# VectorE scales by the root and adds to x two tiles at a time at the joins and the tail

## The chip, the cores and the metric

The kernel runs on one core of one Trainium2 chip. Engines that matter here: TensorE (PE, with its weight loads PEld), VectorE (DVE), ScalarE (ACT) and the DMA queue that SyncE (SP) issues. The metric is device time in microseconds (us) of one execution; three runs of the kernel before gave a median of 2545.05.

## The reference

The reference runs five residual stages on x of 512 tokens by 1024 features: two layers of a mixer (convolution, retention, gated linear attention) and a feed-forward stage, then a second block of feed-forward, attention, feed-forward. Each stage normalises what goes in and what comes out, and adds the latter to x:

```python
x = x + rms_norm(m, norm_mix_post[layer])   # m: output of the mixer
h = rms_norm(x, norm_ffn_pre[layer])        # input of the next stage
f = swiglu(h, w_ffn_gate[layer], w_ffn_up[layer], w_ffn_down[layer])
x = x + rms_norm(f, norm_ffn_post[layer])
```

where `rms_norm(y, w) = y * rsqrt(mean(y*y) + eps) * w` over the 1024 features. The place where one stage's output is scaled and added to x, and the next stage's input is made of it, is called a join. The program has seven such places: three behind a mixer or the attention (mixer joins), three behind a feed-forward stage with a stage to follow (feed-forward joins), and the last feed-forward stage, behind which x goes out (the tail).

## The kernel before, in words

Activations lie transposed: eight tiles of 128 features by 512 tokens. Every product of full precision is made as three products of a high and a low part (lines 516 to 518), so of each weight block ACT makes `w_hi` (L745) and DVE `w_lo` (L749, the *split*), and of each input tile ACT makes `u_hi = x * gain` (L759) and DVE `u_lo = x * gain - u_hi` (L847, `dve_low`). PE takes a tile only when its `u_lo` is there.

Order is written out by hand for each engine; engines meet at semaphores that count. A join goes in two halves of 256 tokens, so that PE still computes the second half of the old stage while the first half is scaled. For each half PE sums the squares over the features, ACT makes the root in two steps (logarithm L791, exponential L794), and DVE runs `dve_half`. It takes the tiles in the order 6, 7, 0, 1, ..., 5 (`K_ORDER`). For the tile at step i it does three things:

- scaling: `out * r` in place (L918), or, where the tile has only just left PE and still lies in its bank (a *late* tile), bank * gain * r (L915). Behind a mixer both of the first two tiles are late, behind a feed-forward stage the second alone, in two pieces;
- addition: `x + out` (L927), which raises `x_ready` by one; ACT waits for that with its `u_hi`;
- `dve_low`, which waits for `u_hi`.

The loop keeps a fixed stagger: at step i the scaling of tile i, the addition of tile i-1, the `dve_low` of tile i-2. At given steps it also makes the `w_lo` of a weight block of the next stage (`splits`): behind the fourth `u_lo` the third block's, and in a feed-forward join behind the second `u_lo` the second block's. In half 1 ACT also squares each tile of x (L761); behind the eighth `u_lo` DVE splits one more block (L749) and adds the squares up (`dve_squares`, L867 to L871).

PE's side of it is `pe_first`, with three weight blocks of the next stage: in half 0 tiles 1 to 4 with the first two blocks, then the same tiles with the third, then the sums for the second root (`pe_sums_half`, L636 to L642), then tiles 5 to 8 with the three blocks; then half 1, tile by tile with the three blocks. Each tile with each block is a group of three products of 256 columns. Behind it comes the fourth block with 512 columns a product, and in its midst the sums of the squares (L628).

In the tail there is no next stage, so no `u_lo` and no splits. SP sends each tile's half out when `x_ready` has counted it:

```python
for i in range(2 * KD):
    k, cols = K_ORDER[i % KD], token_half(i // KD)
    sp.wait_ge(x_ready.sem, x_ready.upto(7, i + 1))
    sp.dma_start(dram["out"][:, k, cols], x[:, k, cols]).then_inc(stored, 16)
```

Of the kernel before, what the change touches and what calls it, by code (L numbers as in the profile page):

```python
# [26 lines left out]
ALU = mybir.AluOpType  # L27
# [4 lines left out]
P = 128  # L32
# [3 lines left out]
KD = D // P  # L36
# [17 lines left out]
TH = T // 2  # L54
LAG = 2
K_ORDER = (6, 7, 0, 1, 2, 3, 4, 5)
# [162 lines left out]
def build(nc, dram):  # L219
    ctx = ExitStack()  # L220
    with ctx:
# [3 lines left out]
        def place(name, shape, dt=F32, offset=None):  # L225
            size = 4 * math.prod(shape[1:])
            if offset is None:
                offset = top[0]
                top[0] += (size + 31) // 32 * 32
                assert top[0] <= nc.sbuf_usable_end, name  # L230
            return nc.alloc_sbuf_tensor_at(name, shape, dt, offset=offset)

        x_at = top[0]
        x = place("x", [P, KD, T])
# [13 lines left out]
        r = place("r", [P, T])  # L248
# [137 lines left out]
        def ev(name, per, credit=0):  # L386
            return Event(sem(name), per, credit)


        x_ready = ev("x_ready", 2 * KD)  # L390
# [6 lines left out]
        t_done = ev("t_done", 2 * (KD - 1))  # L397
# [109 lines left out]
        def token_half(hf):  # L507
            return slice(hf * TH, (hf + 1) * TH)
# [238 lines left out]
        def dve_split(dve, bl, p):  # L747
            dve.wait_ge(hi_split, bl.n(p) + 1)
            nc.vector.tensor_tensor(w_lo[:, bl.slot(p), :], raw[:, bl.raw(p), :],  # L749
                                    w_hi[:, bl.slot(p), :].bitcast(F32), ALU.subtract).then_inc(lo_split, 1)  # L750
# [93 lines left out]
        def dve_low(dve, s, gains, hf, i):  # L844
            cols, k = token_half(hf), K_ORDER[i]
            dve.wait_ge(u_hi_ev.sem, u_hi_ev.upto(s, hf * KD + i + 1))
            nc.vector.scalar_tensor_tensor(u_lo[:, k, cols], x[:, k, cols], gains[:, k:k + 1],  # L847
                                           u_hi[:, k, cols].bitcast(F32), ALU.mult, ALU.subtract).then_inc(u_lo_ev.sem, 1)
# [56 lines left out]
        def dve_half(dve, s, hf, out, gains, next_gains, late, splits):  # L905


            cols, scaled, seen = token_half(hf), {}, 0
            for i in range(KD + LAG):
                if i < KD:  # L910
                    k = K_ORDER[i]
                    if k in late:
                        pieces, free, n = late[k]
                        for bank, to, root in pieces(out[:, k, cols], r[:, cols]):
                            ins = nc.vector.scalar_tensor_tensor(to, bank, gains[:, k:k + 1], root, ALU.mult, ALU.mult)  # L915
                    else:
                        free = None
                        ins = nc.vector.tensor_tensor(out[:, k, cols], out[:, k, cols], r[:, cols], ALU.mult)  # L918
                    if free is None:
                        seen += 1  # L920
                        free, n = t_done.sem, t_done.upto(s, hf * (KD - 1) + seen)
                    scaled[i] = (free, n)
                    ins.then_inc(free, 1)
                if 1 <= i <= KD:
                    k = K_ORDER[i - 1]
                    dve.wait_ge(*scaled[i - 1])
                    nc.vector.tensor_tensor(x[:, k, cols], x[:, k, cols], out[:, k, cols], ALU.add).then_inc(x_ready.sem, 1)  # L927
                if i >= LAG and next_gains is not None:
                    dve_low(dve, s + 1, next_gains, hf, i - LAG)
                    if i in splits:  # L930
                        dve_split(dve, *splits[i])

        def dve_join_ffn(dve, s, f, bl, ou, gains, out, next_gains):

            p, more = 3 * KD, next_gains is not None
            if more:
                dve_split(dve, bl, p)
            dve_last_square(dve, s, KD - 1)
            use = result(ou, KD - 2)
            dve.wait_ge(use.drained, use.n + 2)  # L940
            use = result(ou, KD - 1)
            dve.wait_ge(r_done.sem, r_done.upto(s, 2))
            dve_half(dve, s, 0, out, gains, next_gains, {KD - 1: (down_pieces(use.mem), use.drained, use.n + 2)},
                     {3: (bl, p + 1), 5: (bl, p + 2)})
            dve.wait_ge(r_done.sem, r_done.upto(s, 3))
            dve_half(dve, s, 1, out, gains, next_gains, {KD - 1: (down_pieces(ps[LATE_BANK]), late_out.sem, late_out.upto(f, 1))}, {})
            if more:
                dve_split(dve, bl, p + 3)
                dve_squares(dve, s + 1)

        def dve_join_mix(dve, s, bl, p, ou, e, gains, out, next_gains):

            dve_split(dve, bl, p + KD + 1)
            if s % 2 == 0 and s < 4:
                dve.wait_ge(x_back, 16 * (s // 2 + 1))
            dve_last_square(dve, s, KD - 2)
            use = result(ou, e + KD - 3)
            dve.wait_ge(use.drained, use.n + 2)
            for hf in range(2):
                use = result(ou, e + KD - 2 + hf)  # L960
                late = {KD - 2: (half_pieces(use.mem[:, 0:TH]), None, 0), KD - 1: (half_pieces(use.mem[:, TH:T]), use.drained, use.n + 2)}
                dve.wait_ge(r_done.sem, r_done.upto(s, 2 + hf))
                dve_half(dve, s, hf, out, gains, next_gains, late, {5: (bl, p + KD + 2)} if hf == 0 else {})
            dve_split(dve, bl, p + KD + 3)
            dve_squares(dve, s + 1)
# [2371 lines left out]
```

## Time and profile before

| what | value |
|---|---|
| median of 3 runs | 2545.05 us (2544.9 to 2545.85) |
| the profiled execution's own time | 2544.92 us |
| its span | 2543.1 us |
| PE busy | 2521.9 us, 99% of the span |
| DVE busy | 1913.1 us, 75% |
| ACT busy | 1327.0 us, 52% |
| mean granted TensorE clock | 0.999 |
| chain that ended last | PE 89%, DVE 7%, ACT 2%, issue 2% |

The times come from one profiled execution. The span is the time from its first to its last instruction in the trace. A row of a timeline gives start and length in us, the engine, the line, the operation, what it writes and reads, how many like instructions are merged (x1, x2), and in brackets the idle time of the engine ahead of it with what ended it. An instruction can start a little before the one ahead of it has ended, so lengths of neighbours overlap. The span's share of an engine is an average over many stages; a join takes some 25 us of the 2543.

### The profile page before, as it was taken

The page shows a single profiled execution, that of the slowest core. Times are in us where ns is not written, and L with a number is a line of the kernel's source. Part 1 is how long each engine was busy: PE and PEld are TensorE (multiplying, and loading weights), DVE is VectorE, ACT ScalarE, POOL GpSimd, SP SyncE. Part 2 cuts the span into 40 slices and gives each one's busy share as a digit, 9 for nine tenths or more (in the row PEclk, how much of TensorE's full clock was granted, in tenths as well). Part 3 has the DMA queues.
Part 4 walks back from the last instruction along what each step waited for, and adds up shares of the span by engine and source line. Part 5 has one row for each costly group of instructions (what it writes and reads, how often), then busy time and mean ns, then how long its engine had stood idle before and what let it go on. Part 6 is the DMA issues. An engine that isn't in the chain of part 4 may idle for free.

```text
span 2543.1 us, 42132 instructions
## 1 busy us (share of the span) xinstructions
PE 2521.9 (99%) x17164; PEld 2323.9 (91%) x17164; DVE 1913.1 (75%) x2699; ACT 1327.0 (52%) x2008; POOL 56.6 (2%) x59
## 2 busy tenths in 40 slices
PE   9999999999999999999999999999999999999998
PEld 8888999999989888899999998999989877999987
DVE  6956888699954795688778994598954798698954
ACT  5345645566643534654465563455633467556631
POOL 0021000000000003000000000000000000000000
PEclk9999999999999999999999999999999999999999
DMA  4242332333333324233333333233333430233332
GB/s 158 82 113 88 124 109 84 119 124 108 107 114 94 116 83 133 66 125 106 121 106 116 108 98 114 79 125 116 99 114 104 117 104 2 75 125 114 100 111 83
DMA packets 77217, 266.25 MB, mean 105 GB/s; under 512 B 9600, under 2 KB 12032, under 8 KB 76128
## 3 DMA queue, kind: packets, MB, share of 16 engines
q1 hardware_dynamic: 71136, 254.87, 32.5%
q10 hardware_dynamic: 5888, 8.68, 1.3%
q8 instruction: 137, 2.24, 0.4%
q14 instruction: 56, 0.46, 0.1%
HBM read 251.71 MB, written 4.19 MB: 101 GB/s over the span
## 4 chain that ended last, share of the span: by engine, by line
PE 89%; DVE 7%; ACT 2%; issue 2%; DMA 0%; ACTq 0%; DVEq 0%; SPq 0%
PE bank L516 27%; PE bank L517 27%; PE bank L518 27%; DVE w_lo L749 1%; PE bank L2132 1%; PE bank L2110 1%; PE bank L2096 1%; DVE lev_q L2596 1%; PE bank L1859 1%; ACT w_hi L745 0%; DVE lev_k L2597 0%; DVE c_a L2647 0%; DVE u_lo L847 0%; DVE x L927 0%; PE bank L1843 0%
## 5 line engine op out<-in xcount | busy, mean ns | idle before, releaser
L516 PE MATMUL bank<-u_hi,w_hi 128*128 128x256 f32 (+1 forms) x2352 | 739.7, 315 | 4.2 <-DVE w_lo L749 2.2
L518 PE MATMUL bank<-u_hi,w_lo 128*128 128x256 f32 (+1 forms) x2352 | 728.4, 310 | 0.0
L517 PE MATMUL bank<-u_lo,w_hi 128*128 128x256 f32 (+1 forms) x2352 | 728.4, 310 | 0.0
L749 DVE TENSOR_TENSOR w_lo<-raw,w_hi 128x1024 fp32r<-128x1024 f32 x250 | 310.8, 1247 | 304.2 <-ACT w_hi L745 304.0
L516 PEld LDWEIGHTS bank<-u_hi,w_hi 128*128 128x128 f32 x2352 | 449.1, 191 | 33.8 <-DVE w_lo L749 6.3
L517 PEld LDWEIGHTS bank<-u_lo,w_hi 128*128 128x128 f32 x2352 | 449.2, 191 | 22.9 <-issue 2.4
L518 PEld LDWEIGHTS bank<-u_hi,w_lo 128*128 128x128 f32 x2352 | 449.2, 191 | 21.1
L745 ACT ACTIVATE w_hi<-raw 128x1024 fp32r<-128x1024 f32 x250 | 262.8, 1053 | 306.6 <-PE bank L518 216.0
L517 PE MATMUL bank<-cm,w_hi 128*128 128x256 f32 x1152 | 316.8, 275 | 0.0
L516 PE MATMUL bank<-cm,w_hi 128*128 128x256 f32 x1152 | 316.8, 275 | 0.0
L518 PE MATMUL bank<-cm,w_lo 128*128 128x256 f32 x1152 | 316.8, 275 | 0.0
L516 PE MATMUL bank<-hid_hi,w_hi 128*128 128x512 f32 (+1 forms) x792 | 282.6, 357 | 0.0
L517 PE MATMUL bank<-hid_lo,w_hi 128*128 128x512 f32 (+1 forms) x792 | 281.9, 356 | 0.0
L518 PE MATMUL bank<-hid_hi,w_lo 128*128 128x512 f32 (+1 forms) x792 | 281.9, 356 | 0.0
L1096 ACT ACTIVATE w_hi<-rx 128x1024 fp32r<-128x1024 f32 x144 | 153.7, 1068 | 174.3 <-PE bank L518 85.3
L518 PEld LDWEIGHTS bank<-cm,w_lo 128*128 128x128 f32 x1152 | 221.2, 192 | 0.0
L516 PEld LDWEIGHTS bank<-cm,w_hi 128*128 128x128 f32 x1152 | 221.2, 192 | 0.0
L517 PEld LDWEIGHTS bank<-cm,w_hi 128*128 128x128 f32 x1152 | 221.2, 192 | 0.0
L1300 DVE TENSOR_TENSOR w_lo<-rx,w_hi 128x1024 fp32r<-128x1024 f32 x144 | 175.2, 1217 | 49.6 <-ACT w_hi L1096 49.6
L517 PEld LDWEIGHTS bank<-hid_lo,w_hi 128*128 128x128 f32 x792 | 150.2, 190 | 16.7
L518 PEld LDWEIGHTS bank<-hid_hi,w_lo 128*128 128x128 f32 x792 | 150.2, 190 | 16.6
L516 PEld LDWEIGHTS bank<-hid_hi,w_hi 128*128 128x128 f32 x792 | 150.2, 190 | 16.5
(361 smaller groups left out, 4358.8 us busy)
## 6 DMA issues: line engine op xcount, KB each, us to landing
raw<-in_weights SPq DMA_DIRECT2D x314, 512.0 KB, 3.5
rx<-in_weights SPq DMA_DIRECT2D x72, 512.0 KB, 3.5
xr<-in_weights SPq DMA_DIRECT2D x48, 512.0 KB, 3.6
raw<-in_weights SPq DMA_DIRECT2D x32, 384.0 KB, 3.1
rot_s<-rot_in ACTq DMA_DIRECT2D x32, 128.0 KB, 2.4
q_s<-q_in ACTq DMA_DIRECT2D x52, 64.0 KB, 3.3
x<-in_x SPq DMA_DIRECT2D x4, 512.0 KB, 6.6
ret_mask<-in_ret_mask SPq DMA_DIRECT2D x2, 1024.0 KB, 6.3
```

Source lines behind the costliest of these rows:

```text
L516: nc.tensor.matmul(out, st_hi, mv_hi, start=first, stop=False, skip_group_check=onto)
L517: nc.tensor.matmul(out, st_hi, mv_lo, start=False, stop=False, skip_group_check=onto)
L518: return nc.tensor.matmul(out, st_lo, mv_hi, start=False, stop=last, skip_group_check=onto)
L745: nc.scalar.activation(w_hi[:, bl.slot(p), :], raw[:, bl.raw(p), :], ACT.Copy).then_inc(hi_split, 1)
L749: nc.vector.tensor_tensor(w_lo[:, bl.slot(p), :], raw[:, bl.raw(p), :], w_hi[:, bl.slot(p), :].bitcast(F32), ALU.subtract).then_inc(lo_spl ...
L1096: nc.scalar.activation(w_hi[:, bl.slot(p), :], st_weights(bl, f, j, i), ACT.Copy).then_inc(hi_split, 1)
L1300: nc.vector.tensor_tensor(w_lo[:, bl.slot(p), :], st_weights(bl, f, j, i), w_hi[:, bl.slot(p), :].bitcast(F32), ALU.subtract).then_inc(lo_ ...
L1859: return nc.tensor.matmul(use.mem[:, tok(qt, n)], g_v[:, kt, tok(h)], s, start=first, stop=last)
L2096: mm = nc.tensor.matmul(ps[ou.bank(E_SCORE + 2 * p + h)][:, :], q[rows, tok(it)], k[rows, :], start=n == 0, stop=n == 2)
L2110: mm = nc.tensor.transpose(use.mem[:, tok(j)], prob[:, u % 4, tok(j)], ident_c)
L2132: mm = nc.tensor.matmul(use.mem[head_rows(h), tok(it)], v[:, j, c:c + HD], prob_t[:, (2 * p + h) % 4, tok(j)], start=j == 0, stop=j == TT - 1)
L2596: nc.vector.tensor_tensor(to, right(g_q[rows, :, :]), right(lev_e[rows, :, :]), ALU.mult)
```

## The change

Both kernels do the same arithmetic on the same elements. `dve_half` no longer runs a loop with a fixed stagger. The first two tiles are scaled and added one by one as before. The other six go in pairs of neighbouring tiles (0 and 1, 2 and 3, 4 and 5): one instruction scales both by the root, which is repeated for the second tile (`scale_two`), and one adds both to x and raises `x_ready` by two. So a half has five scalings and five additions where it had eight and eight. `dve_low` and the splits stay single, and a split still stands behind the same `dve_low`. The list at the end sets the new order, for the joins and the tail alike.

```diff
@@ -906,29 +906,61 @@
 
 
             cols, scaled, seen = token_half(hf), {}, 0
-            for i in range(KD + LAG):
-                if i < KD:
-                    k = K_ORDER[i]
-                    if k in late:
-                        pieces, free, n = late[k]
-                        for bank, to, root in pieces(out[:, k, cols], r[:, cols]):
-                            ins = nc.vector.scalar_tensor_tensor(to, bank, gains[:, k:k + 1], root, ALU.mult, ALU.mult)
-                    else:
-                        free = None
-                        ins = nc.vector.tensor_tensor(out[:, k, cols], out[:, k, cols], r[:, cols], ALU.mult)
-                    if free is None:
-                        seen += 1
-                        free, n = t_done.sem, t_done.upto(s, hf * (KD - 1) + seen)
-                    scaled[i] = (free, n)
-                    ins.then_inc(free, 1)
-                if 1 <= i <= KD:
-                    k = K_ORDER[i - 1]
-                    dve.wait_ge(*scaled[i - 1])
-                    nc.vector.tensor_tensor(x[:, k, cols], x[:, k, cols], out[:, k, cols], ALU.add).then_inc(x_ready.sem, 1)
-                if i >= LAG and next_gains is not None:
-                    dve_low(dve, s + 1, next_gains, hf, i - LAG)
-                    if i in splits:
-                        dve_split(dve, *splits[i])
+
+            def scale(i):
+
+                nonlocal seen
+                k = K_ORDER[i]
+                if k in late:
+                    pieces, free, n = late[k]
+                    for bank, to, root in pieces(out[:, k, cols], r[:, cols]):
+                        ins = nc.vector.scalar_tensor_tensor(to, bank, gains[:, k:k + 1], root, ALU.mult, ALU.mult)
+                else:
+                    free = None
+                    ins = nc.vector.tensor_tensor(out[:, k, cols], out[:, k, cols], r[:, cols], ALU.mult)
+                if free is None:
+                    seen += 1
+                    free, n = t_done.sem, t_done.upto(s, hf * (KD - 1) + seen)
+                scaled[i] = (free, n)
+                ins.then_inc(free, 1)
+
+            def scale_two(i):
+
+                nonlocal seen
+                k = K_ORDER[i]
+                roots = r[:, cols].rearrange("p (o n) -> p o n", o=1).to_broadcast([P, 2, TH])
+                seen += 2
+                scaled[i] = (t_done.sem, t_done.upto(s, hf * (KD - 1) + seen))
+                nc.vector.tensor_tensor(out[:, k:k + 2, cols], out[:, k:k + 2, cols], roots, ALU.mult).then_inc(t_done.sem, 2)
+
+            def add(i, n=1):
+
+                k = K_ORDER[i]
+                dve.wait_ge(*scaled[i])
+                nc.vector.tensor_tensor(x[:, k:k + n, cols], x[:, k:k + n, cols], out[:, k:k + n, cols], ALU.add).then_inc(x_ready.sem, n)
+
+            def low(i):
+
+                if next_gains is not None:
+                    dve_low(dve, s + 1, next_gains, hf, i)
+                    if i + LAG in splits:
+                        dve_split(dve, *splits[i + LAG])
+            scale(0)
+            scale(1)
+            add(0)
+            scale_two(2)
+            add(1)
+            low(0)
+            scale_two(4)
+            low(1)
+            add(2, 2)
+            scale_two(6)
+            low(2)
+            add(4, 2)
+            low(3)
+            add(6, 2)
+            for i in range(4, KD):
+                low(i)
 
         def dve_join_ffn(dve, s, f, bl, ou, gains, out, next_gains):
```

In the rows of order below, L918 and L920 scale one tile, L934 scales two, L927 and L940 add one or two, L847 is `dve_low`, L749 a split.

DVE, half 0 of the first mixer join, before: from the addition of the second tile to the split of the third block.

```order
L927 TENSOR_TENSOR x<-x,mix_out 128x256
L847 SCALAR_TENSOR_TENSOR u_lo<-x,par,u_hi 128x256
L918 TENSOR_TENSOR mix_out<-mix_out,r 128x256
L927 TENSOR_TENSOR x<-x,mix_out 128x256
L847 SCALAR_TENSOR_TENSOR u_lo<-x,par,u_hi 128x256
L918 TENSOR_TENSOR mix_out<-mix_out,r 128x256
L927 TENSOR_TENSOR x<-x,mix_out 128x256
L847 SCALAR_TENSOR_TENSOR u_lo<-x,par,u_hi 128x256
L918 TENSOR_TENSOR mix_out<-mix_out,r 128x256
L927 TENSOR_TENSOR x<-x,mix_out 128x256
L847 SCALAR_TENSOR_TENSOR u_lo<-x,par,u_hi 128x256
L749 TENSOR_TENSOR w_lo<-raw,w_hi 128x1024
```

The same stretch after:

```order
L940 TENSOR_TENSOR x<-x,mix_out 128x256
L847 SCALAR_TENSOR_TENSOR u_lo<-x,par,u_hi 128x256
L934 TENSOR_TENSOR mix_out<-mix_out,r 128x2x256
L847 SCALAR_TENSOR_TENSOR u_lo<-x,par,u_hi 128x256
L940 TENSOR_TENSOR x<-x,mix_out 128x2x256
L934 TENSOR_TENSOR mix_out<-mix_out,r 128x2x256
L847 SCALAR_TENSOR_TENSOR u_lo<-x,par,u_hi 128x256
L940 TENSOR_TENSOR x<-x,mix_out 128x2x256
L847 SCALAR_TENSOR_TENSOR u_lo<-x,par,u_hi 128x256
L749 TENSOR_TENSOR w_lo<-raw,w_hi 128x1024
```

Between the first `u_lo` and the split stood three scalings and three additions of one tile; now two and two stand there, of two tiles each. The scalings of the last two tiles, which stood behind the split, are now ahead of the third `u_lo`, and the sixth tile's addition, also behind the split before, is ahead of the fourth. Counted from the start of the half, six scalings and five additions stood ahead of the fourth `u_lo`; now all eight tiles are scaled and six are added there.

DVE, half 0 of the first feed-forward join, before: from the first `u_lo` to the third block's split.

```order
L847 SCALAR_TENSOR_TENSOR u_lo<-x,par,u_hi 128x256
L918 TENSOR_TENSOR ffn_out<-ffn_out,r 128x256
L927 TENSOR_TENSOR x<-x,ffn_out 128x256
L847 SCALAR_TENSOR_TENSOR u_lo<-x,par,u_hi 128x256
L749 TENSOR_TENSOR w_lo<-raw,w_hi 128x1024
L918 TENSOR_TENSOR ffn_out<-ffn_out,r 128x256
L927 TENSOR_TENSOR x<-x,ffn_out 128x256
L847 SCALAR_TENSOR_TENSOR u_lo<-x,par,u_hi 128x256
L918 TENSOR_TENSOR ffn_out<-ffn_out,r 128x256
L927 TENSOR_TENSOR x<-x,ffn_out 128x256
L847 SCALAR_TENSOR_TENSOR u_lo<-x,par,u_hi 128x256
L749 TENSOR_TENSOR w_lo<-raw,w_hi 128x1024
```

The same stretch after:

```order
L847 SCALAR_TENSOR_TENSOR u_lo<-x,par,u_hi 128x256
L934 TENSOR_TENSOR ffn_out<-ffn_out,r 128x2x256
L847 SCALAR_TENSOR_TENSOR u_lo<-x,par,u_hi 128x256
L749 TENSOR_TENSOR w_lo<-raw,w_hi 128x1024
L940 TENSOR_TENSOR x<-x,ffn_out 128x2x256
L934 TENSOR_TENSOR ffn_out<-ffn_out,r 128x2x256
L847 SCALAR_TENSOR_TENSOR u_lo<-x,par,u_hi 128x256
L940 TENSOR_TENSOR x<-x,ffn_out 128x2x256
L847 SCALAR_TENSOR_TENSOR u_lo<-x,par,u_hi 128x256
L749 TENSOR_TENSOR w_lo<-raw,w_hi 128x1024
```

The fifth and sixth tile are now scaled ahead of the second `u_lo`, the last two ahead of the third; the third tile's addition, which stood ahead of the second `u_lo` and the first split, now stands behind both.

DVE, the end of the program (half 1 of the tail), before:

```order
L918 TENSOR_TENSOR ffn_out<-ffn_out,r 128x256
L927 TENSOR_TENSOR x<-x,ffn_out 128x256
L918 TENSOR_TENSOR ffn_out<-ffn_out,r 128x256
L927 TENSOR_TENSOR x<-x,ffn_out 128x256
L918 TENSOR_TENSOR ffn_out<-ffn_out,r 128x256
L927 TENSOR_TENSOR x<-x,ffn_out 128x256
L918 TENSOR_TENSOR ffn_out<-ffn_out,r 128x256
L927 TENSOR_TENSOR x<-x,ffn_out 128x256
L918 TENSOR_TENSOR ffn_out<-ffn_out,r 128x256
L927 TENSOR_TENSOR x<-x,ffn_out 128x256 x2
```

The same after:

```order
L917 SCALAR_TENSOR_TENSOR ffn_out<-bank,par_65,r 128x128 x2
L940 TENSOR_TENSOR x<-x,ffn_out 128x256
L934 TENSOR_TENSOR ffn_out<-ffn_out,r 128x2x256
L940 TENSOR_TENSOR x<-x,ffn_out 128x256
L934 TENSOR_TENSOR ffn_out<-ffn_out,r 128x2x256
L940 TENSOR_TENSOR x<-x,ffn_out 128x2x256
L934 TENSOR_TENSOR ffn_out<-ffn_out,r 128x2x256
L940 TENSOR_TENSOR x<-x,ffn_out 128x2x256 x2
```

The twelve instructions that scaled and added the last six tiles are six, and the last one adds two tiles.

## Rows read from the trace of the kernel before

**Rows 1.** Busy time of each engine, from the page (us, share, instructions).

```profile
PE 2521.9 (99%) x17164; PEld 2323.9 (91%) x17164; DVE 1913.1 (75%) x2699; ACT 1327.0 (52%) x2008; POOL 56.6 (2%) x59
```

**Rows 2.** DVE timeline, first mixer join, first half (start, length, engine, operation, idle).

```profile
485.53 0.88 DVE L915 SCALAR_TENSOR_TENSOR mix_out<-bank,par,r 128x256 f32<-128x256 f32 x2 [5.19 <-ACT r L794]
...
488.66 0.49 DVE L847 SCALAR_TENSOR_TENSOR u_lo<-x,par,u_hi 128x256 fp32r<-128x256 f32 x1 [0.19 <-ACT u_hi L759]
...
490.80 0.48 DVE L847 SCALAR_TENSOR_TENSOR u_lo<-x,par,u_hi 128x256 fp32r<-128x256 f32 x1
491.20 1.22 DVE L749 TENSOR_TENSOR w_lo<-raw,w_hi 128x1024 fp32r<-128x1024 f32 x1
```

**Rows 3.** Timeline of PE, first mixer join, where the third block begins.

```profile
492.47 0.38 PE L516 MATMUL bank<-u_hi,w_hi 128*128 128x256 f32 x1 [0.20 <-DVE w_lo L749]
```

**Rows 4.** Timeline of PE, first mixer join, end of the second half and after.

```profile
507.16 0.28 PE L518 MATMUL bank<-u_hi,w_lo 128*128 128x256 f32 x1
507.27 0.38 PE L516 MATMUL bank<-u_hi,w_hi 128*128 128x512 f32 x1
...
511.15 1.24 PE L628 MATMUL bank<-acc,sq_consts 128*128 128x512 f32 x2
```

**Rows 5.** Timeline of DVE, first feed-forward join, both halves.

```profile
815.94 0.48 DVE L847 SCALAR_TENSOR_TENSOR u_lo<-x,par,u_hi 128x256 fp32r<-128x256 f32 x1 [0.35 <-ACT u_hi L759]
...
820.68 1.22 DVE L749 TENSOR_TENSOR w_lo<-raw,w_hi 128x1024 fp32r<-128x1024 f32 x1
...
825.65 0.42 DVE L918 TENSOR_TENSOR ffn_out<-ffn_out,r 128x256 f32<-128x256 f32 x1 [0.23 <-ACT r L794]
...
826.51 0.42 DVE L927 TENSOR_TENSOR x<-x,ffn_out 128x256 f32<-128x256 f32 x1
...
834.43 0.49 DVE L847 SCALAR_TENSOR_TENSOR u_lo<-x,par,u_hi 128x256 fp32r<-128x256 f32 x1 [0.37 <-ACT u_hi L759]
```

**Rows 6.** Timeline of PE, first feed-forward join.

```profile
821.95 0.38 PE L516 MATMUL bank<-u_hi,w_hi 128*128 128x256 f32 x1 [0.20 <-DVE w_lo L749]
...
823.82 0.59 PE L642 MATMUL bank<-scratch,sq_consts 128*128 128x256 f32 x2
...
836.50 0.38 PE L516 MATMUL bank<-u_hi,w_hi 128*128 128x512 f32 x1
...
840.46 0.67 PE L628 MATMUL bank<-acc,sq_consts 128*128 128x512 f32 x1
```

**Rows 7.** DVE timeline, second half of the tail, first and last instructions.

```profile
2535.21 0.42 DVE L918 TENSOR_TENSOR ffn_out<-ffn_out,r 128x256 f32<-128x256 f32 x1 [1.83 <-ACT r L794]
...
2540.09 0.75 DVE L927 TENSOR_TENSOR x<-x,ffn_out 128x256 f32<-128x256 f32 x2
```

**Rows 8.** Timeline of SP, the last two output transfers (start, length of the issue).

```profile
2540.53 0.33 SPq L1768 DMA_DIRECT2D out<-x  x1
2540.91 0.43 SPq L1768 DMA_DIRECT2D out<-x  x1
```

**Rows 9.** Line L2911: DVE over two half tiles, one operand repeated (ns).

```profile
L2911 DVE TENSOR_TENSOR gated_s<-gated_s,r x12: 691/692/695, 294.5 to 1250.1; 128x512 f32<-128x512 f32 x12
```

**Rows 10.** Timeline of ACT, first mixer join, second half.

```profile
495.41 0.38 ACT L791 ACTIVATE r<-bank 128x256 f32<-128x256 f32 x1
...
497.52 0.51 ACT L759 ACTIVATE u_hi<-x,par 128x256 fp32r<-128x256 f32 x1 [0.33 <-DVE x L927]
...
498.45 0.50 ACT L759 ACTIVATE u_hi<-x,par 128x256 fp32r<-128x256 f32 x1
```

**Rows 11.** Timeline of DVE, first mixer join, second half.

```profile
496.27 0.88 DVE L915 SCALAR_TENSOR_TENSOR mix_out<-bank,par,r 128x256 f32<-128x256 f32 x2 [0.33 <-ACT r L794]
...
504.99 0.48 DVE L847 SCALAR_TENSOR_TENSOR u_lo<-x,par,u_hi 128x256 fp32r<-128x256 f32 x1 [0.38 <-ACT u_hi L759]
...
510.17 0.69 DVE L871 TENSOR_TENSOR acc<-sq_x 128x512 f32<-128x512 f32 x1
```

**Rows 12.** Timeline of ACT, first feed-forward join, where the second root begins.

```profile
824.81 0.36 ACT L791 ACTIVATE r<-bank 128x256 f32<-128x256 f32 x1
```

## The prediction

> **What bounds the kernel now.** I read the page's busy times first. TensorE (PE) is busy 99% of the span and VectorE (DVE) 75% [rows 1], so time taken off DVE is worth something only where PE waits for DVE. Then I read the timelines of the stretches that the change touches: six joins (three behind the mixer, three behind the feed-forward stage, each much alike) and the tail, each in two halves of the tokens. What is to be seen is who waits, and for which instruction.
>
> In a mixer join PE runs out of work in half 0: the products with the third block of weights start at 492.47, after a wait, just behind the w_lo split that DVE issued at 491.20 and ended at 492.42 [rows 2, 3]. That split stands in DVE's queue behind the fourth u_lo (490.80). So the end of half 0's first part is set by *how much DVE does ahead of the fourth u_lo and the split*, not by how much it does in all. In half 1 PE does not wait in a mixer join; it goes straight on to the next block at 507.27 [rows 4]. In a feed-forward join it is the same split that PE waits for (issued 820.68, PE at 821.95) [rows 5, 6].
>
> In the tail DVE's last addition is issued as the second of two at 2540.09, .75 us for both [rows 7], and the last output transfers leave at 2540.53 and 2540.91 [rows 8], .38 apart.
>
> **Prices.** One 256-column instruction lasts .42, two take .75 [rows 7]: start to start .33 (I use .335), the ends overlapping by .08. A pair costs what L2911 costs, the same shape with the same kind of repeated root: .692 [rows 9], so .61 start to start. A pair instead of two saves .06 and delivers both tiles .61 after the start instead of one after .335. By the same .08, a u_lo costs .40 and a w_lo split 1.14 [rows 2]. A hand-over costs .05 (split's end 492.42 to PE's 492.47), and .10 more where PE restarts (that product lasts .38, its neighbours .28) [rows 3, 4]. ScalarE (ACT) makes a u_hi in .50, and in half 1 one tile with its square every .93 [rows 10].
>
> **The change in half 0 of a mixer join.** Ahead of the fourth u_lo DVE used to scale six tiles and add five; now it scales all eight and adds six. From 485.53: two late scalings .80 [rows 2], addition .335, pair .61, addition .335, u_lo (at 487.61), pair .61 to 488.62. The second u_lo waits for ACT and starts at 488.66 as before [rows 2], so the first pairs are hidden by that wait. Then: pair addition from 489.06 to 489.67, its result at 489.75; pair scaling to 490.28; the third u_lo needs u_hi, which needs .05 + .50 + .05 behind 489.75, so 490.35; pair addition from 490.75, fourth u_lo 491.36, split 491.76. Before it was 491.20: **+.55**, and as PE waits for nothing else there, PE is later by as much.
>
> **Half 1 of a mixer join.** The root's logarithm began at 495.41, 2.94 behind PE's restart at 492.47, and DVE at 496.27 [rows 3, 10, 11]. With PE at 493.02 these are 495.96 and 496.82. From there .80 + .335 + .61 + .335 + .40 + .61 + .40 = 3.49 to the first pair addition (500.31), its end at 501.00, u_hi till 501.55, third u_lo at 501.60, done 502.08. PE wants it when 18 of 24 groups of three products remain. A product takes .112 [rows 4], 18 groups 6.05; before, that point lay at 507.27 - 6.05 = 501.22, now it would be 501.77. It waits until 502.08 + .05 + .10 = 502.23, and the next block starts at 508.28: **+1.01** in all, +.46 of it in half 1. Before there was no wait here, since tile by tile the third u_lo came earlier.
>
> What follows is later still. The third to eighth u_hi now come from ACT back to back: the last starts at 501.05 + 5 x .93 = 505.70, the last u_lo at 506.25 against 504.99 [rows 11], +1.26. The split and the sums of squares hang on it; their end goes from 510.86 [rows 11] to 512.12. PE takes these sums at 511.15 [rows 4], that is 512.16 now; with hand-over and restart 512.27. So +.1, and I take **+1.1** per mixer join. Bounds: .55 (half 1 absorbs its part) and 1.26 (everything DVE is late is paid).
>
> **Feed-forward joins.** The first u_lo waited .35 for ACT [rows 5]; the first pair costs .28 more than one scaling and is hidden there. From 815.94: u_lo .40, pair .61, u_lo .40, split 1.14 to 818.49, pair addition ending 819.18, pair scaling to 819.71; third u_lo at 819.18 + .60 = 819.78, pair addition from 820.18, fourth u_lo 820.79, split 821.19 against 820.68: +.51. PE restarts at 822.46. Its sums ended at 824.41 [rows 6], but the logarithm began only at 824.81 [rows 12], since ACT was still making u_hi; now ACT is done early, and it begins at 824.41 + .51 + .05 = 824.97: +.16, so DVE starts half 1 at 825.81 [rows 5]. To the first addition .86 [rows 5], then 2.69 as above: pair addition at 829.36, its end 830.05, third u_lo 830.65, done 831.13, PE 831.28, next block 837.33 against 836.50 [rows 6]: **+.83**. The sums of squares shift the same way (last u_lo 830.10 + 4.65 + .55 = 835.30 against 834.43 [rows 5], +.87); PE takes them at 840.46 [rows 6]. I take **+.85** each, bounds .5 and .9.
>
> **The tail.** No u_lo there, so DVE gains: from 2535.21, .335 + .52 + .335 + .61 + .335 + .61 + .61 + .61 + .61 puts the last pair addition at 2539.79, ended 2540.48, against 2540.09 + .75 = 2540.84 [rows 7]. But SP sends tile by tile, .38 apart when it is behind [rows 8]. The pair before ends at 2539.87: sends at 2539.90 and 2540.28; the last two then at 2540.66 and **2541.04**, against 2540.91. So +.1: the .36 saved on DVE turns into a queue on SP. Bounds: 0 (no backlog from the pair before: sends at 2540.51 and 2540.89) and +.4 (one more send of .38 in the queue).
>
> **Sum.** 3 x 1.1 + 3 x .85 + .1 = 5.95; the hand-overs of .05 are on the high side (.03 in places would take .1 off a join), so I take **+5.7**. The profiled execution took 2544.92 with a span of 2543.1; 2550.6 by that. It lies .13 under the median of the runs, 2545.05, so **2550.7** is predicted.
>
> DVE is at 75% of the span, and PE waits in half 0 for one certain instruction in its queue [rows 1, 3]. The Trainium skill, "Perfetto Trace Analysis", section "Optimizing Scalar/DVE Operations", has a rule for either case: grouping into larger operations helps where the engine is saturated; where it is not, but makes bubbles on others, breaking instructions up lets work be done sooner. By the first the sum would be the first rival's -4.7; by the second it is a loss, as counted above.
>
> **Rivals.**
> *The saving arrives (faster).* Six pairs a half save 6 x .06 = .36; if in both halves of a join PE waited for DVE's last u_lo or the sums and not for the third tile or the split, 12 halves and the tail would give 13 x .36 = 4.7, so 2540.4. It decides as soon as the last tile of a half is the one waited for. For it: PE does take the sums of squares hard behind DVE (840.46). Against: the split that ends PE's wait in half 0 stands in the middle of the queue, and ACT's .93 a tile lies under half 1. Chance .04. The skill's "VectorE: DVE Perf Modes", section on the TRN2 errata, speaks for this one: a large tile pays its fixed latency once; rows 9 against rows 7 show that saving, .06 a pair.
> *Only half 0 is paid.* If PE's wait for the third tile in half 1 doesn't come (ACT or DVE a little faster than my count), 3 x .55 + 3 x .51 + .1 = 3.3: 2548.3. For: in a mixer join half 1 had slack. Against: it needs .3 to .5 less on a chain of known lengths. Chance .25.
> *All that DVE is late is paid.* 3 x 1.26 + 3 x .9 + .4 = 6.9, and the next blocks' splits behind it may add some tenths: 2552.3. Chance .13.
> *Nothing moves* (pairs hidden everywhere, 2545): needs PE's wait at 492.47 to be for something else. Chance .04.
> The forecast: .54.
>
> **Range and chances.** 2548.0 to 2552.4 holds the forecast (alone 2549.7 to 2551.6), the half-0 case and most of the dear one. A difference of .2% (5.1 us, so 2550.1) is about what a measurement of this kernel can tell from none. Slower by more: three quarters of the forecast and all of the dear case, .53. Within: the rest of the forecast, half 0 alone, nothing: .43. Faster: .04.
>
> **What would show it.** The split of the third block some .5 later behind the root in each join, PE's restart with it; a wait of PE for the third u_lo in half 1; DVE idle between half 0 and half 1 (1 us and more, .33 and .23 before); in the tail four sends .38 apart, the last near .1 later. Wrong, if the splits are not later, or PE passes half 1 without a wait, or the sends are not queued.

## The result and the profile after

The changed kernel takes 2551.6 us (median of 13 runs, 2550.45 to 2552.3), the kernel before 2546.11 (13 runs, 2544.9 to 2546.43). The ratio is 1.0022, with a 95% interval from 1.0015 to 1.0029: slower by some 5.6 us, just at the .2% that I named as what a measurement can tell. The forecast was 2550.7, counted from three runs of before whose median was 2545.05; counted in differences it was +5.7 and came out as +5.5 (medians) or +5.9 (span of the profiled executions, 2549.0 against 2543.1). TensorE's granted clock is 0.999 in both. One execution of a later kernel (the early split with single instructions) took 5322.19 us, twice as long as its others; it is in that kernel's median and not in its ratio.

The page's busy times come first, as in [rows 1].

```profile
PE 2525.2 (99%) x17164; PEld 2326.1 (91%) x17164; DVE 1908.4 (75%) x2615; ACT 1324.6 (52%) x2008; POOL 56.6 (2%) x59
```

DVE has 84 instructions and 4.7 us of work less, so the grouping did what it says, and the kernel is slower all the same. Next are PE's waits (total us, times, longest): one row of the kernel before, in which PE waited for no `u_lo` in the joins,

```profile
PE bank L516 <- DVE w_lo L749: 2.2, 8, 0.7
```

and the two rows of the kernel after:

```profile
PE bank L516 <- DVE u_lo L847: 2.5, 6, 0.6
PE bank L516 <- DVE w_lo L749: 2.2, 8, 0.7
```

The waits for the split are as they were; six waits for a `u_lo` are new, one in each join. The next fence is DVE's timeline in half 0 of the first mixer join, which stands against [rows 2].

```profile
485.57 0.88 DVE L917 SCALAR_TENSOR_TENSOR mix_out<-bank,par,r 128x256 f32<-128x256 f32 x2 [5.19 <-ACT r L794]
...
488.71 0.48 DVE L847 SCALAR_TENSOR_TENSOR u_lo<-x,par,u_hi 128x256 fp32r<-128x256 f32 x1
489.11 0.68 DVE L940 TENSOR_TENSOR x<-x,mix_out 128x512 f32<-128x512 f32 x1
489.71 0.69 DVE L934 TENSOR_TENSOR mix_out<-mix_out,r 128x512 f32<-128x512 f32 x1
490.38 0.48 DVE L847 SCALAR_TENSOR_TENSOR u_lo<-x,par,u_hi 128x256 fp32r<-128x256 f32 x1
490.78 0.68 DVE L940 TENSOR_TENSOR x<-x,mix_out 128x512 f32<-128x512 f32 x1
491.38 0.48 DVE L847 SCALAR_TENSOR_TENSOR u_lo<-x,par,u_hi 128x256 fp32r<-128x256 f32 x1
491.77 1.22 DVE L749 TENSOR_TENSOR w_lo<-raw,w_hi 128x1024 fp32r<-128x1024 f32 x1
...
496.85 0.48 DVE L917 SCALAR_TENSOR_TENSOR mix_out<-bank,par,r 128x256 f32<-128x256 f32 x1 [1.67 <-ACT r L794]
```

The second `u_lo` starts where it did. The split starts 6.20 behind the root's first scaling (491.77 - 485.57), against 5.67 before: +.53. PE in the same join, against [rows 3, 4]:

```profile
490.91 0.38 PE L516 MATMUL bank<-u_hi,w_hi 128*128 128x256 f32 x1 [0.62 <-DVE u_lo L847]
...
493.05 0.38 PE L516 MATMUL bank<-u_hi,w_hi 128*128 128x256 f32 x1 [0.20 <-DVE w_lo L749]
...
501.70 0.27 PE L518 MATMUL bank<-u_hi,w_lo 128*128 128x256 f32 x1
502.11 0.38 PE L516 MATMUL bank<-u_hi,w_hi 128*128 128x256 f32 x1
...
508.25 0.38 PE L516 MATMUL bank<-u_hi,w_hi 128*128 128x512 f32 x1
...
512.19 0.78 PE L628 MATMUL bank<-acc,sq_consts 128*128 128x512 f32 x1
```

The new wait of .62 is for the third `u_lo` of half 0. It isn't what ends the first part: PE waits again, .20 as before, for the split. In half 1 the trace prints no idle time at 502.11, but two products that stood .11 apart start .41 apart, and the one behind the gap lasts .38: that is a wait of .30. To see why, read half 1 in two engines. DVE first, against [rows 11]:

```profile
500.31 0.69 DVE L940 TENSOR_TENSOR x<-x,mix_out 128x512 f32<-128x512 f32 x1
500.91 0.69 DVE L934 TENSOR_TENSOR mix_out<-mix_out,r 128x512 f32<-128x512 f32 x1
501.57 0.48 DVE L847 SCALAR_TENSOR_TENSOR u_lo<-x,par,u_hi 128x256 fp32r<-128x256 f32 x1
...
506.17 0.48 DVE L847 SCALAR_TENSOR_TENSOR u_lo<-x,par,u_hi 128x256 fp32r<-128x256 f32 x1 [0.44 <-ACT u_hi L759]
...
511.35 0.69 DVE L871 TENSOR_TENSOR acc<-sq_x 128x512 f32<-128x512 f32 x1
```

and ACT, against [rows 10]:

```profile
501.03 0.51 ACT L759 ACTIVATE u_hi<-x,par 128x256 fp32r<-128x256 f32 x1 [0.97 <-DVE x L940]
...
505.64 0.49 ACT L759 ACTIVATE u_hi<-x,par 128x256 fp32r<-128x256 f32 x1
```

ACT stands idle .97 until the pair addition is done (500.31 + .69 = 501.00), makes `u_hi` from 501.03, the third `u_lo` follows at 501.57 and is done at 502.05, and PE goes on at 502.11. From there ACT's five further tiles take .92 each, and the last `u_lo` and the sums of squares hang on them.

In a feed-forward join the rows of PE that answer to [rows 6] are these.

```profile
823.51 0.38 PE L516 MATMUL bank<-u_hi,w_hi 128*128 128x256 f32 x1 [0.20 <-DVE w_lo L749]
...
832.21 0.38 PE L516 MATMUL bank<-u_hi,w_hi 128*128 128x256 f32 x1 [0.20 <-DVE u_lo L847]
...
838.34 0.38 PE L516 MATMUL bank<-u_hi,w_hi 128*128 128x512 f32 x1
...
842.29 0.67 PE L628 MATMUL bank<-acc,sq_consts 128*128 128x512 f32 x1
```

PE entered this join 1.11 late from the mixer join. Without that, the third block begins at 822.40 (+.45), the next block's products at 837.23 (+.73), the sums at 841.18 (+.72).

Last is SP, whose sends end the program, to be read against [rows 8]. The tail's last half starts with its first scaling by the root at 2540.76 here and at 2535.21 before, so 5.55 was lost ahead of it; the rest is the tail's own.

```profile
2545.41 0.33 SPq L1800 DMA_DIRECT2D out<-x  x1
```

That is the first of the last four; they start at 2545.41, 2545.78, 2546.26 and 2546.75. Less 5.55 the last one leaves at 2541.20, against 2540.91: +.29, and the span's end is later by .30 too. (DVE's last addition ends 5.22 behind that scaling, 5.63 before, so DVE did gain .41 there.)

The sum can be read from one join's first scaling by the root to the next one's. The seven starts are 485.53, 813.64, 1297.45, 1625.57, 1954.94, 2199.63 and 2527.75 before, and 485.57, 814.75, 1299.44, 1628.62, 1958.72, 2204.11 and 2533.30 after. So .04 stood ahead of the first join, and from join to join 1.07, .88, 1.06, .73, .70 and 1.07 were added. Of the .88 some .14 arose behind the join, in the second mixer, where PE's products come later by .04 (those from 933.84 on, by before's times) and by another .10 (from 1090.00 on). A mixer join therefore costs 1.07 and a feed-forward join .70 to .74, the six together 5.4; with .18 outside the joins and .30 in the tail that is the span's 5.85.

### The profile page after: what moved, and what is told of

It is laid out like the page before. It is cut to its first block, busy times and chain, and to the rows that moved or that the text cites. A ratio compares the mean times of both kernels' runs of the same rounds, so it can differ in the third digit from the quotient of the medians.

```text
span 2549.0 us, 42090 instructions
## 1 busy us (share of the span) xinstructions
PE 2525.2 (99%) x17164; PEld 2326.1 (91%) x17164; DVE 1908.4 (75%) x2615; ACT 1324.6 (52%) x2008; POOL 56.6 (2%) x59
## 4 chain that ended last, share of the span: by engine, by line
PE 88%; DVE 8%; issue 2%; ACT 2%; DMA 0%; ACTq 0%; DVEq 0%; SPq 0%
PE bank L516 27%; PE bank L517 27%; PE bank L518 27%; DVE w_lo L749 1%; PE bank L2164 1%; PE bank L2142 1%; PE bank L2128 1%; DVE lev_q L2628 1%; PE bank L1891 1%; DVE u_lo L847 1%; DVE x L940 1%; DVE lev_k L2629 0%; DVE mix_out L934 0%; DVE c_a L2679 0%; DVE ffn_out L934 0%
## 5 line engine op out<-in xcount | busy, mean ns | idle before, releaser
L749 DVE TENSOR_TENSOR w_lo<-raw,w_hi 128x1024 fp32r<-128x1024 f32 x250 | 311.0, 1247 | 305.1 <-ACT w_hi L745 305.0
```

## The experiments

All nine are built on the changed kernel. Its fixed list is replaced by a table that gives DVE's order for each half: `s` scales one tile, `S` two (the tile named and the next), `a` adds one, `A` two, `l` is `dve_low`, and `W1`, `W2` are the splits of the second and third block. With before's orders it issues what the kernel before does, with after's what the kernel after does. Lines of these kernels stand 14 further on (the split is L763, `u_lo` L861, PE's product L530). Places in a join are given behind its first scaling by the root, against before.

### Half 0 alone, half 1 alone, the tail alone

The first two divide the joins, with single tiles in the other half and in the tail; the third has pairs in the tail and nowhere else. Half 0 alone, set against before's order:

```diff
 mixer, half 0
-s0 s1 a0 s2 a1 l0 s3 a2 l1 s4 a3 l2 s5 a4 l3 W2 s6 a5 l4 s7 a6 l5 a7 l6 l7
+s0 s1 a0 S2 a1 l0 S4 l1 A2 S6 l2 A4 l3 W2 A6 l4 l5 l6 l7
```

> Pairs in half 0 of the six joins only; half 1 and the tail as before. Theory (order: DVE does more ahead of the fourth u_lo and the third block's split): the split is .5 us later behind its root in every join, PE restarts .5 later, and half 1 keeps its slack, so a mixer join costs .5 and a feed-forward join .35 (there ACT held the second root anyway): 3 x .5 + 3 x .35 = 2.6, 2548.7. Rival (a pair is dear by itself, wherever it stands): half of the whole loss, 2.8. They are told apart by the trace: with the first, PE shows no wait for the third u_lo in half 1. Rival (all of the loss comes from half 1): 0.

Measured: 2547.79 against 2545.43, ratio 1.0008 [0.9999, 1.0017]. The split is late by .52 (mixer) and .45 (feed-forward), the sums of squares by .52 and .20, and PE meets no wait for the third `u_lo` in half 1. The interval of the ratio holds 1, so the time alone would not show a loss; the places do. The feed-forward's .20 was expected as .35: ACT's root there comes only .12 later.

> Pairs in half 1 of the six joins only; half 0 and the tail as before. Theory: the split of half 0 is where it was; PE waits for the third u_lo of half 1, .35 in a mixer join and .7 in a feed-forward join (there PE had no slack); with the sums of squares .45 and .75 a join: 3.6, 2549.7. With half 0 alone (2.6) that is more than the whole change costs in the joins (5.5), since a later root hides a part of half 1's loss. Rival (half 1 absorbs its part): 0 to .5.

This one uses the order `s0 s1 a0 S2 a1 l0 S4 l1 A2 S6 l2 A4 l3 A6 l4 l5 l6 l7` in half 1 alone. Measured: 2548.65 against 2545.43, ratio 1.0013 [1.0004, 1.0022]. Half 0 is as before, and PE waits in half 1 just as in the kernel after. Its timeline, first mixer join:

```profile
501.03 0.28 PE L532 MATMUL bank<-u_hi,w_lo 128*128 128x256 f32 x1
501.44 0.38 PE L530 MATMUL bank<-u_hi,w_hi 128*128 128x256 f32 x1
```

The same gap of .41 between two products .11 apart. The sums are late by .46 (mixer) and .60 (feed-forward), 3.2 in all where 3.6 was expected. By the same places the whole change costs 1.00 and .72. So in a mixer join the two halves add up (.52 + .46). In a feed-forward join they would make .80 (.20 + .60), so there some .08 of one half's loss is hidden by the other's.

> Pairs in the tail only, joins as before. Read in the trace, from the first scaling of the last half to the end of the program: before 7.92 us, changed kernel 8.22. Theory (DVE ends .41 earlier but four sends queue on SP): 8.2. Rival (the .3 come with the state in which the joins leave the program): 7.5 to 7.9.

Measured: 2545.12 (one run). The joins are where they were; from the first scaling of the tail's last half to the end 8.22 pass, as in the kernel after, against 7.92 before. So +.30 is the tail's own, and more than the +.1 forecast.

### The order without the grouping

Every pair is written as two single instructions, in after's order.

```diff
-S2 a1 l0 S4 l1 A2 S6 l2 A4 l3 W2 A6
+s2 s3 a1 l0 s4 s5 l1 a2 a3 s6 s7 l2 a4 a5 l3 W2 a6 a7
```

> The order of the changed kernel in all six joins, but every pair is two instructions of one tile one behind the other; tail as before. Theory (the order costs, the grouping itself saves .06 a pair): the third u_lo, the split and what follows come later still, 1.4 a mixer join and 1.3 a feed-forward join: 8.1, 2554. Rival (the grouped instruction costs: it is long, or lets ACT start two tiles at once): near before or well under the changed kernel, 2546 to 2549.

Measured: 2554.28, ratio 1.0033 [1.0020, 1.0045], more than with pairs. PE's waits:

```profile
PE bank L530 <- DVE u_lo L861: 4.5, 9, 0.8
PE bank L530 <- DVE w_lo L763: 2.2, 8, 0.7
```

A join loses 1.45 (mixer) and 1.21 (feed-forward), by the sums of squares, against 1.00 and .72 with pairs. Grouping therefore *gave back* about .46 and .49 a join, out of the .7 that twelve instructions fewer could give at .06 each; what costs is the order in which the change issues them. The intervals of the two ratios overlap, so this rests on the places in the joins.

### What in the order costs

Two theories could still explain half 0: the amount of work ahead of the split, as I had put it, or one chain from DVE over ACT back to DVE. Here the last pair's scaling, .60 of work, is moved behind the split.

```diff
 mixer, half 0
-s0 s1 a0 S2 a1 l0 S4 l1 A2 S6 l2 A4 l3 W2 A6 l4 l5 l6 l7
+s0 s1 a0 S2 a1 l0 S4 l1 A2 l2 A4 l3 W2 S6 A6 l4 l5 l6 l7
```

> The changed kernel's joins, but in half 0 the scaling of the last pair stands behind the third block's split, so that DVE does .6 us less ahead of it; tail as before. Theory of the prediction, taken by its words (the work that DVE does ahead of the fourth u_lo and the split sets the time): the split .6 earlier than in the changed kernel, about where it was before, and half 0's loss is gone: 3.6 us slower than before. Rival (a chain of hand-overs: the third u_lo must wait for the pair's addition and then for ACT's u_hi, .57, which is just as long as that scaling): the split is where it is in the changed kernel, and DVE idles .6 there: 5.5 us slower than before.

Measured: 2551.1 against 2545.63, ratio 1.0021 [1.0011, 1.0031]. Half 0 did not move from where the kernel after has it. DVE in the first mixer join (its root scaling at 485.58):

```profile
489.12 0.68 DVE L954 TENSOR_TENSOR x<-x,mix_out 128x512 f32<-128x512 f32 x1
490.38 0.48 DVE L861 SCALAR_TENSOR_TENSOR u_lo<-x,par,u_hi 128x256 fp32r<-128x256 f32 x1 [0.58 <-ACT u_hi L773]
490.78 0.68 DVE L954 TENSOR_TENSOR x<-x,mix_out 128x512 f32<-128x512 f32 x1
491.38 0.48 DVE L861 SCALAR_TENSOR_TENSOR u_lo<-x,par,u_hi 128x256 fp32r<-128x256 f32 x1
491.78 1.22 DVE L763 TENSOR_TENSOR w_lo<-raw,w_hi 128x1024 fp32r<-128x1024 f32 x1
```

Where the pair's scaling stood DVE is idle for .58, and the split is at 6.20 again. What sets the third `u_lo` is the pair addition's end (489.80) and ACT's `u_hi` behind it (.58); the scaling under it was free.

It was free by little: in the kernel after the scaling would have let the third `u_lo` start at 490.31 (489.71 + .60), and the chain over ACT let it start at 490.38. Where the pairs are written as singles, DVE's own work is the later of the two. There ACT ends the third `u_hi` by 490.14, and the third `u_lo` starts only behind the last of DVE's scalings, without a pause (ACT's row, then DVE's):

```profile
489.62 0.91 ACT L773 ACTIVATE u_hi<-x,par 128x256 fp32r<-128x256 f32 x2 [0.94 <-DVE x L954]
```

```profile
489.84 0.75 DVE L934 TENSOR_TENSOR mix_out<-mix_out,r 128x256 f32<-128x256 f32 x2
490.51 0.47 DVE L861 SCALAR_TENSOR_TENSOR u_lo<-x,par,u_hi 128x256 fp32r<-128x256 f32 x1
```

If it is this chain that costs the kernel after its half 0, an order that keeps every pair but starts the pair addition of tiles 2 and 3 earlier, and puts other work and the split under the later ones, must win half 0 back.

```diff
 mixer, half 0
-s0 s1 a0 S2 a1 l0 S4 l1 A2 S6 l2 A4 l3 W2 A6 l4 l5 l6 l7
+s0 s1 a0 S2 a1 l0 A2 l1 S4 l2 l3 W2 S6 A4 A6 l4 l5 l6 l7
 half 1
-s0 s1 a0 S2 a1 l0 S4 l1 A2 S6 l2 A4 l3 A6 l4 l5 l6 l7
+s0 s1 a0 S2 a1 l0 A2 l1 S4 l2 l3 S6 A4 l4 A6 l5 l6 l7
```

> All pairs of the change kept, two instructions for six tiles each way as there, in another order: in half 0 the addition of the third and fourth tile comes ahead of the second u_lo, and the last pair's scaling with the additions of the last two pairs behind the split; in half 1 the last pair's scaling and both last additions behind the fourth u_lo. Tail as before. Theory (the loss is order and hand-overs, not pairs): a mixer join .05, a feed-forward join .25 slower than before, 0.9 in all, PE's waits for the third u_lo gone in both halves. Rival (a pair is late as such, since it brings its first tile .27 later): 3 us slower than before or more.

Measured: 2546.54 against 2545.63, ratio 1.0003 [0.9993, 1.0012]. With as many pairs as the kernel after, the loss is gone but for some .7 (3 x .09 + 3 x .14): the split comes .73 (mixer) and .81 (feed-forward) *earlier* than before, and the sums are late by .09 and .14. The wait has moved to the fifth `u_lo` of half 1, which now stands behind a pair addition of its own. DVE there:

```profile
501.20 0.69 DVE L954 TENSOR_TENSOR x<-x,mix_out 128x512 f32<-128x512 f32 x1
502.46 0.48 DVE L861 SCALAR_TENSOR_TENSOR u_lo<-x,par,u_hi 128x256 fp32r<-128x256 f32 x1 [0.58 <-ACT u_hi L773]
```

and PE, which had to wait for it:

```profile
503.00 0.38 PE L530 MATMUL bank<-u_hi,w_hi 128*128 128x256 f32 x1 [0.31 <-DVE u_lo L861]
```

### A version that beats both kernels

The next order adds most tiles singly, since ACT waits for them (the last two of half 0 and the third and fourth of half 1 stay pairs), pairs the scalings of the last six, and moves the third block's split up ahead of the scalings of the last four tiles (in a feed-forward join, the last two). The tail is as before.

```diff
 mixer, half 0
-s0 s1 a0 S2 a1 l0 S4 l1 A2 S6 l2 A4 l3 W2 A6 l4 l5 l6 l7
+s0 s1 a0 S2 a1 l0 a2 a3 l1 l2 l3 W2 S4 S6 a4 a5 A6 l4 l5 l6 l7
 feed-forward, half 0
-s0 s1 a0 S2 a1 l0 S4 l1 W1 A2 S6 l2 A4 l3 W2 A6 l4 l5 l6 l7
+s0 s1 a0 S2 a1 a2 a3 l0 l1 W1 l2 S4 l3 W2 S6 a4 a5 A6 l4 l5 l6 l7
 half 1
-s0 s1 a0 S2 a1 l0 S4 l1 A2 S6 l2 A4 l3 A6 l4 l5 l6 l7
+s0 s1 a0 S2 a1 l0 A2 l1 S4 l2 a4 a5 l3 S6 l4 a6 l5 a7 l6 l7
```

> Joins in a new order: in half 0 only the first four tiles are scaled and added ahead of the third block's split (in a feed-forward join the fifth and sixth are scaled there too, while ACT is late), the rest in pairs behind it; in half 1 pairs of scalings, with most additions single. Tail as before. Theory (what stands ahead of the fourth u_lo and the split sets the time): the split is 1.3 us earlier behind the root in a mixer join than before and .65 in a feed-forward join, PE waits no more for it, 1.1 and .6 a join: 5.1 us faster than before, 2540. Rival (pairs cost, wherever they stand): slower than before or the same.

Measured: 2540.0 against 2545.73, ratio 0.9977 [0.9968, 0.9986]. DVE, half 0 of the first mixer join:

```profile
485.70 0.88 DVE L931 SCALAR_TENSOR_TENSOR mix_out<-bank,par,r 128x256 f32<-128x256 f32 x2 [5.19 <-ACT r L808]
...
488.16 0.75 DVE L954 TENSOR_TENSOR x<-x,mix_out 128x256 f32<-128x256 f32 x2
488.84 1.28 DVE L861 SCALAR_TENSOR_TENSOR u_lo<-x,par,u_hi 128x256 fp32r<-128x256 f32 x3
490.04 1.22 DVE L763 TENSOR_TENSOR w_lo<-raw,w_hi 128x1024 fp32r<-128x1024 f32 x1
491.18 1.29 DVE L948 TENSOR_TENSOR mix_out<-mix_out,r 128x512 f32<-128x512 f32 x2
```

The split starts 4.34 behind the root's scaling (5.67 before, 6.20 after), and PE no longer waits in any join: the row for `u_lo` is gone from its waits, and of eight for the split three are left, all elsewhere. The sums are early by 1.09 (mixer) and .76 (feed-forward).

The same order with every pair written as two single instructions tells how much of this is the grouping's.

```diff
-S2 ... S4 S6 a4 a5 A6
+s2 s3 ... s4 s5 s6 s7 a4 a5 a6 a7
```

> The same order with every pair as two single instructions; tail as before. Theory: nearly all of the gain is the order: .8 a mixer join (the fifth u_lo a little late for PE there) and .6 a feed-forward join, 4.3 us faster than before; so the grouping's own share is .8 us. Rival (the gain of the first is the grouping's): near before.

Measured: 2541.19 against 2545.73, ratio 0.9982 [0.9973, 0.9991]; the sums are early by .84 and .62. So the order gives 3 x .84 + 3 x .62 = 4.4 of 5.55, and the pairs .25 and .14 a join, 1.2 in all. Times alone would not separate the two kernels, since their intervals overlap; the places in the joins do.

### Sending the tail in pairs

The tail's pairs wait in a queue of sends; here SP sends a pair as one transfer. The joins are as before.

```diff
-for i in range(2 * KD):
-    sp.wait_ge(x_ready.sem, x_ready.upto(7, i + 1))
-    sp.dma_start(dram["out"][:, k, cols], x[:, k, cols])
+for i, n in ((0, 1), (1, 1), (2, 2), (4, 2), (6, 2)):
+    sp.wait_ge(x_ready.sem, x_ready.upto(7, hf * KD + i + n))
+    sp.dma_start(dram["out"][:, k:k + n, cols], x[:, k:k + n, cols])
```

> Pairs in the tail only, and SP sends each pair as one transfer of 256 KB: five sends a half for eight. Read in the trace, from the first scaling of the last half to the end: before 7.92, changed kernel 8.22. Theory (four sends in a queue on SP eat DVE's .41): the last send at 5.25 for 5.99, a transfer of twice the bytes a few tenths longer: 7.6 to 7.8. Rival (the transfers themselves, not the sends, are the queue): 8.1 or more.

Measured: 2545.87 (one run); from the first scaling of the tail's last half to the end 7.97, where 7.6 to 7.8 was expected. That is better than the kernel after (8.22) and not better than before (7.92): the last send leaves earlier (5.25 behind the scaling, 5.70 before), but it carries twice as much. Its rows of DMA issues (KB each, median us from issue to landing):

```profile
out<-x SPq DMA_DIRECT2D x6, 256.0 KB, 2.2
...
out<-x SPq DMA_DIRECT2D x4, 128.0 KB, 1.7
```

The .45 gained ahead of the last send is lost behind it. Pairs in the tail gain nothing with either kind of send.

## Why the prediction was right, point by point

- **Direction and size.** Forecast +5.7, measured +5.5 to +5.9, by the likeliest case: both halves pay, and half 1 pays more through ACT's chain. That the total came so close is in part luck. The terms of the six joins, less the .25 taken off for hand-overs, make 5.6 and measured 5.4; the tail measured .2 more than its term, and .18 arose outside the joins, for which there was no term. The errors point both ways and nearly cancel.
- **Half 0 of a mixer join**, +.55: measured +.53. The split, PE's restart and the second half's root move together, as counted.
- **Half 1 of a mixer join**, PE at the next block +1.01 and sums +1.1. Less the .04 by which this join starts late, PE's next block is +.94 and the sums +1.00 (512.19 against 511.15); from root to root a mixer join costs 1.07. The third `u_lo` was forecast for 501.60 (501.57), the last `u_hi` for 505.70 (505.64), the last `u_lo` for 506.25 (506.17).
- **Feed-forward joins**, +.85 each: .72. Half 0 is .45 where I had .51, the second half's first scaling by the root comes .13 later where I had .16, and in half 1 the third `u_lo` starts 4.78 behind the root's scaling (831.67 against 826.89) where I had 4.84. Inside the bounds of .5 to .9, but too dear by .4 over three joins.
- **The tail**, +.1: .30. This is the term that was mis-sized. The mechanism (a queue on SP) is right: with pairs in the tail alone the same .30 came. I spaced all sends by .38, from one pair of rows [rows 8]. In a queue of four only the second send starts .38 behind the first; the third and fourth take .47 and .49. My upper bound of .4 held it.
- **One step was right in its number and wrong in its words.** I wrote that the end of half 0's first part is set by "how much DVE does ahead of the fourth u_lo and the split". The run with the last pair's scaling moved behind the split took .60 of DVE's work away there and changed nothing. In the kernel after it is set by hand-overs: pair addition, ACT's `u_hi`, third `u_lo`. The words would hold for the same order in singles, where the work ahead ends later than that chain. My working had that chain in it (489.75 to 490.35), and the number came from there; the sentence did not follow from it.
- **The rivals.** That the saving arrives fell with the first trace: PE waits for the third `u_lo`, which a pair's addition makes later, and the last `u_lo` of half 1 comes later too, not earlier. The saving of the grouping itself does arrive against singles in the same order: .46 and .49 a join in the change's order, .25 and .14 in the order with the early split. That only half 0 pays fell with half 1 alone (ratio above 1, and a wait of PE in each join). That all of DVE's lateness is paid came close: the last `u_lo` of a mixer join is late by 1.14 behind its root, of which PE pays 1.00, in a feed-forward join by .73, of which it pays .72. There this rival hardly differs from the forecast.

The Trainium skill, "Perfetto Trace Analysis", section "Optimizing Scalar/DVE Operations", says that grouping can help where an engine is saturated, and that breaking instructions up may let work be done sooner where an engine isn't saturated but makes bubbles on another. Here DVE is busy for 75% and made bubbles on PE, so the second half would apply. The trace doesn't bear it out for breaking up alone: the change's order with single instructions lost more a join (1.45 and 1.21 against 1.00 and .72), and the fastest kernel of the study keeps three pairs of scalings a half. What took the bubbles away was another order.

## What to carry to other kernels

Judge a regrouping by the order that comes with it. Grouping by itself gained against singles in both orders that were tried (some 2.9 and 1.2 us); the change lost because its order put the addition that ACT waits for behind other work. With every pair kept, that addition moved up and the last pairs moved behind the split, most of the loss was gone. So before regrouping, look for the instructions that end another engine's wait (here the third tile's addition and one split in a queue) and ask what can go behind them; that gave 4.4 us where the grouping gave 1.2. Whether the additions that ACT waits for should be single was not tried by itself: the fastest kernel changes their place as well. A queue of transfers behind the last instruction is priced by its own spacing at that length, not by the first two sends.

## What had not been expected

In the attention stage ACT issues four transfers `q_s<-q_in` in a row. In the kernel before, three of them take 1.89, and ACT goes on:

```profile
1997.97 1.89 ACTq L2522 DMA_DIRECT2D q_s<-q_in  x3
```

In five of the eleven profiles of this study the last of the four blocks ACT for 1.55 to 2.09 instead of .61, in work that the change doesn't touch. Here is ACT in the fastest kernel:

```profile
1993.50 3.35 ACTq L2561 DMA_DIRECT2D q_s<-q_in  x3
1996.94 1.06 ACT L759 ACTIVATE w_hi<-raw 128x1024 fp32r<-128x1024 f32 x1 [2.92 <-issue]
```

and PE behind it:

```profile
1999.32 0.48 PE L530 MATMUL bank<-u_hi,w_hi 128*128 128x512 f32 x1 [1.07 <-DVE w_lo L763]
```

ACT's `w_hi` is late, so are the split and PE, by .56 to 1.1. That is as large as the spread of most kernels' runs (2544.9 to 2546.43 before), and a span from a single profile is uncertain by it; places counted from the join's own root are not. Why the issue blocks in some executions stays open.

The second thing is the price of a pair: 42 pair scalings took .679 to .687, start to start .60, though the root is repeated for the second tile, close to the .692 of [rows 9].
